# The embedding gate's projection as seven block products for each pair of row tiles, with its first weights asked for earlier

## The chip, the cores and the metric

The kernel runs on one core of a Trainium2 chip. The metric is the device time of one execution in microseconds (us); lower is better.

## What is computed

The program is two transformer blocks, one after the other, in fp32. The part that changes is the last step of the first block, where an embedding `p`, projected and normalised, is added to the hidden state `h` through a gate:

```python
h = h + 0.5 * swiglu(rms_norm(h, g_ffn2[i]), w_ffn2_gate[i], w_ffn2_up[i], w_ffn2_down[i])
gate = jax.nn.sigmoid(rms_norm(h, g_ple_in[i]) @ w_ple_gate[i] + b_ple_gate[i])
h = h + gate * rms_norm(p[i] @ w_ple_proj[i], g_ple_out[i])
...
h = h + mixer(rmsnorm(h, norm_mix_g[l]), w_in[l], w_uk[l], w_uv[l], w_up_a[l], w_up_b[l], w_o[l], pos, topk)
```

`h` is 512 tokens by 1024 features, `w_ple_gate` is 1024 by 1024. The second block begins with a norm of the new `h` (its 16 meta tokens ahead, so 528 columns).

## The kernel before

Everything is kept transposed: a feature is a partition, a token a column. The hidden state `h1` is 8 row tiles of 128 features by 512 tokens, `xnT` the normalised copy of it. Each engine has its own program, written out by hand, and they meet at semaphores; there is no scheduler. An engine does its instructions in the order of the code, and a wait holds back all that stands behind it.

The stage of the gate is `ple_sp`, `ple_pe`, `ple_act`, `ple_dve` and `ple_pool` (lines 1531 to 1580). Its parts:

- The norm (`norm_pe`, `norm_act`, `norm_dve`): the sum of squares on TensorE (L72), logarithm and exponential on ScalarE (L342, L344), then VectorE writes the eight rows of `xnT` (L350).
- `residual_sp` loads `w_ple_gate` in eight chunks of 128 output columns (512 KB, L372) into two slots of SBUF in turn, each when the products of its slot's last chunk are done (`w_used`).
- `residual_pe` (L385) does eight matmuls 128x128 by 128x512 for each chunk. The trace shows each fp32 matmul as two records, so 64 matmuls stand there as 128.
- ScalarE takes the sigmoid of each result (L1557), and squares the rows that are done for the next norm (L1551). VectorE multiplies the gate by the projected embedding `pproj` (L1573) and adds the term to the row (L1576). GpSimd adds up the squares (L321). TensorE then sums them (`norm_front_pe`, `norm_pe`, L72) and the second block begins.

Ahead of it runs the second feed-forward (`ffn_sp`, `ffn_pe`, `ffn_act`, `ffn_dve`). It already uses the scheme that the change brings to the gate: a product of two matrices cut into 2x2 blocks is made of seven block products (P1 to P7) in place of eight, of sums of weight blocks (S1 to S4, by `weight_sums`, L693 to L698) and sums of token blocks (L712 to L717), and VectorE puts the results together. There the weights of one matmul lie in three slots (`raw(m)`), loaded in turn (L558 for the last products, `w_ffn_down`, L648), and `ffn_sp` ends with a wait for the last product.

```python
for m in range(3, MATS):
    ...
    elif old >= 2 * FPAIRS:
        sp.wait_ge(d_prod, d_done(rnd, old - 2 * FPAIRS))
```

Of the kernel before, what the change touches and what calls it, by code (L numbers as in the profile page):

```python
# [198 lines left out]
def program(nc, I, out, dbg=None, stop=99):  # L199

    ctx = ExitStack()
    with ctx:
# [1333 lines left out]
        def ple_pe(pe):  # L1536
            norm_pe(pe, G1, SQ_FFN)
            tiles = count("pe", xn_ready)
            after("pe", xn_ready, KD)
            residual_pe(pe, KD, lambda a: xnT[:, a, 0:S1], row_ready=tiles)  # L1540
            norm_front_pe(pe, G2, SQ_PLE)

        def ple_act(act):
# [9 lines left out]
            for n in range(KD):  # L1553
                s, ready, use = ring.chunk()
                act.wait_ge(w_used[s], use + 1)
                act.wait_ge(pgate_free, n + 1)
                nc.scalar.activation(pgate[:, n % 2, :], PS[:, 4 + n % 2, :], ACT.Sigmoid,  # L1557
                                     bias=g["b_ple_gate"][:, n:n + 1]).then_inc(pgate_ready, 1)
                if n > 0:
                    squared(n - 1)  # L1560
# [4 lines left out]

        def ple_dve(dve):
            ring = rings["dve"]
            norm_dve(dve, G1, h1, g["g_ple_in"])
            with dve.Fori(0, KD // 2) as i:
                for k in range(2):  # L1570
                    dve.wait_ge(pgate_ready, i * 2 + (k + 1))
                    row = h1[:, ds(i * 2 + k, 1), :]
                    nc.vector.tensor_tensor(pterm[:, k:k + 1, :], pgate[:, k:k + 1, :],  # L1573
# [1965 lines left out]
```

## Time and profile of the kernel before

| | |
|---|---|
| device time, median of three runs | 2434.81 us (2432.96 to 2438.28) |
| the profiled execution's own time | 2434.41 us |
| its span in the trace | 2432.4 us |
| TensorE busy | 92% of the span |
| VectorE, ScalarE, GpSimd busy | 40%, 18%, 3% |
| granted TensorE clock, mean | 0.959 |
| the gate's products (L385 of this stage) | 1235.97 to 1293.90 us |

The span is what the trace covers; 2.0 us of the profiled execution's time lie outside it. All places below are microseconds from the start of the span. Nearly all of the span has TensorE busy until the second block's experts, where the DMA engines are full. A row of a timeline has start, length, engine, line, operation, what is written and read, and the count; in brackets stands how long the engine had been idle ahead of it, and who released it.

### The profile page before, as it was taken

What the parts mean: (1) busy time and instruction counts of PE and PEld (TensorE: products, weight loads), DVE (VectorE), ACT (ScalarE), POOL (GpSimd) and SP (SyncE); (2) the same over time, 40 slices, a digit from 0 to 9 for tenths busy, and PEclk for the clock granted to TensorE, in tenths of its full rate; (3) what the DMA queues carried; (4) which work ended last, traced back from release to release, by engine and by line L of the source; (5) the groups of instructions that cost most, each with busy time, mean ns of one, the idle gap of its engine ahead of it and who ended that gap; (6) DMA issues with size and microseconds to landing.
All of it is one profiled execution on the core that took longest, in us unless ns stands there. A gap on an engine that the chain in (4) does not pass through costs nothing.

```text
span 2432.4 us, 25942 instructions
## 1 busy us (share of the span) xinstructions
PE 2233.1 (92%) x10025; PEld 1522.6 (63%) x10025; DVE 966.8 (40%) x1936; ACT 444.5 (18%) x837; POOL 84.5 (3%) x112
## 2 busy tenths in 40 slices
PE   8999999998989999999999999998999687778786
PEld 6888888454764788887846886666875332222232
DVE  5455533223672454543432246756651410000014
ACT  2010100244352100100111114542113000000001
POOL 0000000000001000000010000100000000000000
PEclk9999999999999999999999999999999798998898
DMA  4132321310022322332123122000232699999996
GB/s 154 52 104 70 100 82 61 101 46 24 1 70 63 112 87 70 104 109 67 59 69 93 35 70 65 5 16 27 93 128 86 272 426 426 426 427 427 427 392 283
DMA packets 177160, 348.36 MB, mean 143 GB/s; under 512 B 18212, under 2 KB 147364, under 8 KB 156578
## 3 DMA queue, kind: packets, MB, share of 16 engines
q1 hardware_dynamic: 170912, 332.08, 36.9%
q0 software_dynamic: 5536, 12.71, 1.5%
q10 hardware_dynamic: 610, 2.17, 0.2%
q8 instruction: 69, 1.13, 0.2%
q14 instruction: 33, 0.27, 0.0%
HBM read 337.50 MB, written 16.45 MB: 146 GB/s over the span
## 4 chain that ended last, share of the span: by engine, by line
PE 75%; DMA 15%; DVE 4%; ACT 2%; issue 1%; DVEq 1%; SPq 1%; POOLq 0%; ACTq 0%
PE PS L617 19%; PE PS L648 11%; DMA M<-w 11%; PE PS L3228 7%; PE PS L72 7%; PE PS L2572 5%; PE PS L385 5%; DMA M<-w_ffn_up 3%; PE PS L2757 2%; PE PS L972 2%; PE PS L1741 1%; PE PS L999 1%; PE PS L942 1%; PE PS L1238 1%; PE PS L1259 1%
## 5 line engine op out<-in xcount | busy, mean ns | idle before, releaser
L617 PE MATMUL PS<-M 128*128 128x256 f32 x2464 | 542.3, 383 | 9.8 <-DMA M<-w_ffn_up 5.8
L617 PEld LDWEIGHTS PS<-M 128*128 128x128 f32 x2464 | 470.8, 192 | 82.2 <-DMA M<-w_ffn_up 13.3
L3228 PE MATMUL PS<-M 128*64 128x512 f32 x1536 | 366.0, 636 | 83.7 <-DMA M<-w 60.6
L3228 PEld LDWEIGHTS PS<-M 128*64 128x64 f32 x1536 | 114.3, 147 | 323.2 <-issue 221.8
L648 PE MATMUL PS<-M 128*128 128x256 f32 x1232 | 270.3, 381 | 5.0 <-DVE M L740 2.6
L648 PEld LDWEIGHTS PS<-M 128*128 128x128 f32 x1232 | 234.7, 191 | 42.5 <-issue 10.6
L72 PE MATMUL PS<-M 128*128 128x264 f32 (+1 forms) x710 | 171.4, 402 | 5.0 <-DVE M L350 3.7
L3318 DVE TENSOR_TENSOR M<-M,PS 128x512 f32<-128x512 f32 x16 | 11.0, 689 | 414.5 <-PE PS L3228 414.5
L743 DVE TENSOR_TENSOR M<-M,PS 128x256 f32<-128x256 f32 x220 | 92.7, 421 | 201.2 <-PE PS L617 197.1
L72 PEld LDWEIGHTS PS<-M 128*128 128x128 f32 x710 | 134.8, 192 | 35.9 <-issue 9.1
L2572 PE MATMUL PS<-M 128*128 128x264 f32 x616 | 140.5, 390 | 6.1 <-DVE M L2671 4.6
L2572 PEld LDWEIGHTS PS<-M 128*128 128x128 f32 x616 | 117.2, 192 | 29.1 <-DVE M L2671 5.1
L385 PE MATMUL PS<-M 128*128 128x512 f32 x256 | 113.3, 605 | 4.5 <-DMA M<-w_ple_gate 4.4
L693 DVE TENSOR_TENSOR M<-M 128x512 f32<-128x512 f32 (+1 forms) x68 | 46.7, 686 | 118.7 <-DMA M<-w_ffn_down 104.4
L385 PEld LDWEIGHTS PS<-M 128*128 128x128 f32 x256 | 49.6, 194 | 68.3 <-issue 65.6
L678 ACT ACTIVATE M<-M 128x256 f32<-128x256 f32 x66 | 27.5, 417 | 325.1 <-DVE M L743 325.1
L3297 ACT ACTIVATE M<-PS 128x1024 f32<-128x1024 f32 x16 | 16.4, 1024 | 349.6 <-PE PS L3228 349.6
L321 POOL TENSOR_TENSOR M<-M 128x512 f32<-128x512 f32 (+1 forms) x20 | 27.6, 1381 | 1054.3 <-ACT M L314 991.8
L2757 PE MATMUL PS<-M 128*128 128x512 f32 x128 | 56.7, 596 | 0.0
L972 PE MATMUL PS<-M 128*128 128x512 f32 x128 | 56.1, 595 | 0.0
L694 DVE TENSOR_TENSOR M<-M 128x512 f32<-128x512 f32 (+1 forms) x68 | 48.7, 716 | 0.0
L696 DVE TENSOR_TENSOR M<-M 128x512 f32<-128x512 f32 (+1 forms) x68 | 46.0, 676 | 6.3
(396 smaller groups left out, 2234.5 us busy)
## 6 DMA issues: line engine op xcount, KB each, us to landing
M<-w SPq DMA_DIRECT2D x128, 1024.0 KB, 19.8
M<-w SPq DMA_DIRECT2D x32, 2048.0 KB, 23.5
M<-w_ffn_gate SPq DMA_DIRECT2D x22, 1024.0 KB, 5.5
M<-w_ffn_up SPq DMA_DIRECT2D x22, 1024.0 KB, 5.3
M<-w_ffn_down SPq DMA_DIRECT2D x16, 1024.0 KB, 5.1
M<-w_in SPq DMA_DIRECT2D x13, 1024.0 KB, 5.3
M<-w_in SPq DMA_DIRECT2D x25, 512.0 KB, 3.9
M<-w_ffn_down SPq DMA_DIRECT2D x8, 768.0 KB, 4.5
```

Source lines behind the costliest of these rows:

```text
L72: last = nc.tensor.matmul(PS[lo:lo + m, bank + c, 0:self.n], lhsT, rhs[:, c * self.n:(c + 1) * self.n], start=start, stop=stop)
L385: last = nc.tensor.matmul(PS[:, 4 + k, :], slot(s, 0, tiles, P)[:, a, :], rhs(a), start=a == 0, stop=a == tiles - 1)
L617: last = nc.tensor.matmul(PS[:, 3 * half + BANK[p], 0:HALF], lhs[:, a, :], rhs[:, a, :], start=p in FIRST and a == 0, stop=p in LAST and a ...
L648: last = nc.tensor.matmul(down_bank(name), lhs[:, c, :], rhs[lo + c], start=q == 0 and c == 0, stop=q == len(DOWN_PARTS) - 1 and c == n - 1)
L693: nc.vector.tensor_tensor(wsum(m, "S1"), A(1, 0), A(1, 1), ALU.add).then_inc(weights_summed, 1)
L694: nc.vector.tensor_tensor(wsum(m, "S3"), A(0, 0), A(1, 0), ALU.subtract).then_inc(weights_summed, 1)
L696: nc.vector.tensor_tensor(wsum(m, "S2"), wsum(m, "S1"), A(0, 0), ALU.subtract).then_inc(weights_summed, 1)
L743: nc.vector.tensor_tensor(dest, a, b, ALU.add).then_inc(block_taken, 1)
L972: last = nc.tensor.matmul(PS[:, bank, :], slot(s, k * KD * P, KD, P)[:, a, :], xnT[:, a, 0:S1], start=a == 0, stop=a == KD - 1)
L2572: last = nc.tensor.matmul(gbank(c, BANK[p]), lhs[:, a, :], rhs[:, a, :], start=p in ("P1", "P6", "P5") and a == 0, stop=p in ("P2", "P4", ...
L2757: nc.tensor.matmul(PS[:, n % 2, :], ZT[:, a, lo:lo + P], WO[:, a, 512 * half:512 * half + 512], start=a == 0, stop=False)
L3228: last = nc.tensor.matmul(PS[ROWS * k:ROWS * k + ROWS, bank, :], wide[:, a * P + ROWS * k:a * P + ROWS * k + ROWS], weights(k), start=star ...
```

## The change

The eight output tiles become four pairs `j` of two tiles. One chunk of weights is now 1024 by 256 (1 MB), four chunks in all, still in two slots. For each pair there are seven products of four matmuls 128x128 by 128x256 (P1, P5, P6, P2, P7, P3, P4), P1 and P2 of the first two pairs ahead of all. VectorE makes four sums of weight blocks for each pair, four sums of token blocks once, and takes five results out of PSUM for each pair (U2, U3, C11, C01, C10); ScalarE copies P1 out and takes the sigmoid of the four quarters. Pair 1's weight sums stand behind U2 of pair 0, those of pairs 2 and 3 behind the last take of the pair two before. The multiplication by `pproj` and the addition to the row stay as they were, one for each of the eight rows. P4 of each pair is followed by a drain of TensorE, which frees the slot. The first chunk is asked for in `ffn_sp`, after the feed-forward's third last chunk of products; for that, the feed-forward's three slots are numbered another way. The second chunk is asked for at the start of `ple_sp`, ahead of the two tables, the third and fourth when a slot comes free.

```diff
         def raw(m):
-            return at(WORK0 + 5120 + 2048 * m if m < 3 else WS0 + 2048 * (m % 3), 8, 2 * P)
+            return at(WORK0 + 5120 + 2048 * m if m < 3 else WS0 + 2048 * ((m + 2) % 3), 8, 2 * P)
...
+            if rnd == 1:
+                sp.wait_ge(d_prod, d_done(rnd, len(DOWN_CHUNKS) - 3))
+                s, ready, use = ring.chunk()
+                sp.wait_ge(w_used[s], use)
+                sp.dma_start(slot(s, 0, KD, 2 * P), wcols("w_ple_gate", 0, 2 * P)).then_inc(w_ready[s], 16)
             sp.wait_ge(d_prod, d_done(rnd, len(DOWN_CHUNKS) - 1))
...
+        Q_PRODUCTS = ("P1", "P5", "P6", "P2", "P7", "P3", "P4")
+        Q_EARLY = [(0, "P1"), (1, "P1"), (0, "P2"), (1, "P2")]
+        Q_ORDER = Q_EARLY + [(j, name) for j in range(DPAIRS) for name in Q_PRODUCTS if (j, name) not in Q_EARLY]
+        q_prod, q_took, q_act, q_wsum, q_tok = d_s, d_x, d_p, d_c, d_av
+        def q_bank(j, name):
+            return PS[:, 3 * (j % 2) + {"P1": 0, "P2": 0, "P6": 1, "P7": 1, "P4": 1, "P5": 2, "P3": 2}[name], 0:HALF]
...
         def ple_sp(sp):
-            sp.dma_start(cos2, I["c_cos2"]).then_inc(tables_in, 16)
-            sp.dma_start(sin2, I["c_sin2"]).then_inc(tables_in, 16)
-            residual_sp(sp, "w_ple_gate", KD)
+            for j in range(1, DPAIRS):
+                s, ready, use = ring.chunk()
+                sp.wait_ge(w_used[s], use)
+                sp.dma_start(slot(s, 0, KD, 2 * P), wcols("w_ple_gate", 2 * P * j, 2 * P)).then_inc(w_ready[s], 16)
+                if j == 1:
+                    sp.dma_start(cos2, I["c_cos2"]).then_inc(tables_in, 16)
+                    sp.dma_start(sin2, I["c_sin2"]).then_inc(tables_in, 16)
...
         def ple_pe(pe):
-            residual_pe(pe, KD, lambda a: xnT[:, a, 0:S1], row_ready=tiles)
+            for j, name in Q_ORDER:
+                s, ready, use = places[j]
...
+                elif name == "P7":
+                    pe.wait_ge(q_took, q_taken(j, "U2"))
+                elif name == "P4":
+                    pe.wait_ge(q_took, q_taken(j, "U3"))
+                elif name == "P3":
+                    pe.wait_ge(q_took, q_taken(j, "C11"))
...
+                for a in range(4):
+                    last = nc.tensor.matmul(q_bank(j, name), lhs[:, a, :], rhs[:, a, :],
...
+                if name == "P4":
+                    pe.drain().then_inc(w_used[s], 1)
...
         def ple_dve(dve):
+            def weights_may_be_summed(j):
+                s, ready, use = places[j]
+                dve.wait_ge(w_ready[s], ready)
+                if j >= 2:
+                    dve.wait_ge(q_prod, q_done(j - 2, "P3"))
...
+            gate_weight_sums(0)
             norm_dve(dve, G1, h1, g["g_ple_in"])
...
+            for j in range(DPAIRS):
+                dve.wait_ge(q_act, q_acted(j, "P1"))
+                done(j, "P6")
+                taken(QU2, first, q_bank(j, "P6"))
+                if j == 0:
+                    gate_weight_sums(1)
+                done(j, "P7")
+                taken(QU3, first, q_bank(j, "P7"))
...
+                dve.drain()
+                taken(QC[:, 0, :], QU3, q_bank(j, "P5"))
+                done(j, "P3")
+                taken(QC[:, 1, :], QU2, q_bank(j, "P3"))
+                done(j, "P4")
+                taken(QC[:, 2, :], first, q_bank(j, "P4"))
+                if j + 2 < DPAIRS:
+                    gate_weight_sums(j + 2)
+                for mt, name in ((0, "C01"), (1, "C10")):
+                    dve.wait_ge(q_act, q_acted(j, name))
...
+                    nc.vector.tensor_tensor(pterm[:, mt, :], pgate[:, j % 2, mt, :], pproj[:, 2 * j + mt, :], ALU.mult)
                     dve.drain()
+                    nc.vector.tensor_tensor(row, row, pterm[:, mt, :], ALU.add).then_inc(acc_free, 1)
```

VectorE, the stage of the gate, before: behind the norm's rows (L350) a loop of two rows, run four times, of a product (L1573) and an addition (L1576).

```order
L350 SCALAR_TENSOR_TENSOR M<-M 128x512 x7
L1573 ISA [waits pgate_ready]
L1573 TENSOR_TENSOR M<-M 128x512
L1576 ISA
L1576 TENSOR_TENSOR M<-M 128x512
L1571 REGISTER_ALU
L1573 ISA [waits pgate_ready]
L1573 TENSOR_TENSOR M<-M 128x512
L1576 ISA
L1576 TENSOR_TENSOR M<-M 128x512
```

The same engine after the change, from U3 of pair 0 (L1700 are the takes, L1676 weight sums, here those of pair 2, L1733 and L1735 the product and addition of a row; d_s counts products, d_p what ScalarE did, w_ready0 is the load into slot 0).

```order
L1700 TENSOR_TENSOR M<-M,PS 128x256 [waits d_s]
L1700 TENSOR_TENSOR M<-M,PS 128x256
L1700 TENSOR_TENSOR M<-M,PS 128x256 [waits d_s] x2
L1676 TENSOR_TENSOR M<-M 128x512 [waits d_s,w_ready0]
L1676 TENSOR_TENSOR M<-M 128x512 x3
L1733 TENSOR_TENSOR M<-M 128x512 [waits d_p]
L1735 TENSOR_TENSOR M<-M 128x512
L1733 TENSOR_TENSOR M<-M 128x512 [waits d_p]
L1735 TENSOR_TENSOR M<-M 128x512
L1700 TENSOR_TENSOR M<-M,PS 128x256 [waits d_s,d_p]
```

Between the last take of pair 0 and the first take of pair 1 (the last row) there now stand four weight sums with a wait for a load, and the two rows.

SyncE, which asks for the loads, before: the tables, and then a loop of two chunks of 128 columns.

```order
L558 DMA M<-w_ffn_down 128x6x256 [waits d_prod]
L1532 DMA M<-c_cos 128x528 [waits d_prod]
L1533 DMA M<-c_sin 128x528
L368 UNCONDITIONAL_BRANCH
L368 ISA
L372 ISA [waits w_used0]
L372 DMA M<-w_ple_gate 128x8x128
L372 ISA [waits w_used1]
L372 DMA M<-w_ple_gate 128x8x128
```

The same after the change: one chunk of 256 columns in the feed-forward (L565), three in the gate's stage (L1581).

```order
L558 DMA M<-w_ffn_down 128x6x256 [waits d_prod]
L565 DMA M<-w_ple_gate 128x8x256 [waits w_used0,d_prod]
L1581 DMA M<-w_ple_gate 128x8x256 [waits w_used1,d_prod]
L1583 DMA M<-c_cos 128x528
L1584 DMA M<-c_sin 128x528
L1581 DMA M<-w_ple_gate 128x8x256 [waits w_used0]
L1581 DMA M<-w_ple_gate 128x8x256 [waits w_used1]
```

The third and fourth chunk wait for a slot (w_used0, w_used1), which TensorE frees behind P4 of pairs 0 and 1.

## Rows read from the trace of the kernel before

**Rows 1.** Chain of waits that ended last: start, length, what.

```profile
1207.68 21.17 PE PS L648 x98
...
1230.02 5.72 DMA M<-w_ple_gate
...
1235.97 57.95 PE PS L385 x128
...
1293.93 0.69 ACT M L1557
1294.62 0.54 ACT M L1551
...
1295.21 3.13 PE PS L72 x12
```

**Rows 2.** Timeline of the norm ahead of the gate's products.

```profile
1231.60 0.69 ACT L342 ACTIVATE M<-PS,M 128x512 f32<-128x512 f32 x1 [1.64 <-PE PS L72]
...
1234.30 5.39 DVE L350 SCALAR_TENSOR_TENSOR M<-M 128x512 f32<-128x512 f32 x8 [5.00 <-ACT M L344]
...
1235.97 57.93 PE L385 MATMUL PS<-M 128*128 128x512 f32 x128 [4.40 <-DMA M<-w_ple_gate]
```

**Rows 3.** Stretches: length, busy time and count by engine, granted clock (PEclk), DMA.

```profile
core 0: us, PE busy (x) PEld busy (x) DVE busy (x) ACT busy (x) POOL busy (x), PEclk, DMA share, GB/s
1100.00:1140.00 40.00, 40.00 (x184) 33.88 (x183) 12.90 (x26) 1.79 (x3) 0.00 (x0) 1.00 0.30 99
...
1239.00:1240.00 1.00, 1.00 (x2) 0.34 (x1) 0.69 (x2) 0.00 (x0) 0.00 (x0) 0.50 0.00 0
...
1241.00:1242.00 1.00, 1.00 (x3) 0.53 (x2) 0.00 (x0) 0.00 (x0) 0.00 (x0) 0.74 0.00 0
```

**Rows 4.** Groups by line, feed-forward's last products: busy us, mean ns of one record.

```profile
L648 PE MATMUL PS<-M 128*128 128x256 f32 x613 | 136.3, 383 | 3.8 <-DVE M L806 2.4 <-DVE M L740 1.3
```

**Rows 5.** The loads of w_ffn_down (1 MB), and VectorE, which waits for one.

```profile
DMA to landing us min/median/max: 4.3/5.0/5.8
...
M<-w_ffn_down SPq DMA_DIRECT2D x16, 1024.0 KB, 5.1
...
1126.40 0.69 DVE L693 TENSOR_TENSOR M<-M 128x512 f32<-128x512 f32 x1 [10.28 <-DMA M<-w_ffn_down]
```

**Rows 6.** Timeline: weight sums and takes on VectorE, and TensorE waiting for one.

```profile
1189.14 0.69 DVE L693 TENSOR_TENSOR M<-M 128x512 f32<-128x512 f32 x1 [0.16 <-PE PS L648]
...
1191.92 0.42 DVE L788 SCALAR_TENSOR_TENSOR M<-PS,M 128x256 f32<-128x256 f32 x1
1192.25 0.41 DVE L806 COPY M<-PS 128x256 f32<-128x256 f32 x1
1192.76 0.42 DVE L809 TENSOR_TENSOR M<-M,PS 128x256 f32<-128x256 f32 x1
1192.82 14.01 PE L648 MATMUL PS<-M 128*128 128x256 f32 x56 [2.44 <-DVE M L806]
```

**Rows 7.** Timeline of the gate's stage: rows on VectorE alone, and beside GpSimd.

```profile
1246.72 0.69 DVE L1573 TENSOR_TENSOR M<-M 128x512 f32<-128x512 f32 x1 [7.03 <-ACT M L1557]
...
1260.90 1.40 POOL L321 TENSOR_TENSOR M<-M 128x528 f32<-128x528 f32 x1 [39.89 <-ACT M L1551]
...
1261.34 1.51 DVE L1576 TENSOR_TENSOR M<-M 128x512 f32 x1 [0.20 <-issue]
```

**Rows 8.** Stretches behind other idle times of TensorE: clock at half, back, half again.

```profile
802.00:805.00 3.00, 2.93 (x7) 2.41 (x8) 3.00 (x5) 0.44 (x1) 0.00 (x0) 0.50 0.96 324
...
808.00:809.00 1.00, 1.00 (x6) 0.87 (x6) 1.00 (x1) 0.26 (x1) 0.00 (x0) 0.98 1.11 350
...
1194.00:1195.00 1.00, 1.00 (x3) 0.75 (x3) 0.91 (x4) 0.00 (x0) 0.00 (x0) 0.50 0.11 36
1197.00:1198.00 1.00, 1.00 (x5) 0.83 (x5) 0.91 (x3) 0.00 (x0) 0.00 (x0) 0.92 0.00 0
```

**Rows 9.** Timeline: the feed-forward's start, token sums of 1024 elements, next norm's start.

```profile
802.07 20.23 PE L617 MATMUL PS<-M 128*128 128x256 f32 x79 [3.64 <-DVE M L350]
...
806.66 1.23 DVE L712 TENSOR_TENSOR M<-M 128x1024 f32<-128x1024 f32 x1
...
1301.99 33.30 PE L72 MATMUL PS<-M 128*128 128x264 f32 x141 [3.67 <-DVE M L350]
```

More of the change, by code:

```diff
@@ new lines, in program, with q_raw, q_sum @@
+        Q_SUM_NO = {"S1": 1, "S2": 2, "S3": 3, "S4": 4}
+        Q_TOK_NO = {0: 1, 1: 2, 2: 3, 3: 4}
+        QB_ = [[xnT[:, 4 * k:4 * k + 4, HALF * n:HALF * n + HALF] for n in range(2)] for k in range(2)]
+        def q_raw(s, mt, k):
+            return slot(s, 0, KD, 2 * P)[:, 4 * k:4 * k + 4, mt * P:(mt + 1) * P]
+        def q_sum(j, name):
+            return at(WORK0 + 1056 + 2048 * (j % 2) + 512 * (Q_SUM_NO[name] - 1), 4, P)
+        def q_bank(j, name):
+            return PS[:, 3 * (j % 2) + {"P1": 0, "P2": 0, "P6": 1, "P7": 1, "P4": 1, "P5": 2, "P3": 2}[name], 0:HALF]
@@ L1536, in ple_pe @@
         def ple_pe(pe):
+            ring = rings["pe"]
             norm_pe(pe, G1, SQ_FFN)
@@ L1547, in ple_act, with first_copied, gate @@
             rows = after("act", acc_free, KD) - KD
+            for j in range(DPAIRS):
+                ring.chunk()
+            def first_copied(j):
+                act.wait_ge(q_prod, q_done(j, "P1"))
+                if j >= 2:
+                    act.wait_ge(q_took, q_taken(j - 2, "C10"))
+                nc.scalar.activation(QP1[:, j % 2, :], q_bank(j, "P1"), ACT.Copy).then_inc(q_act, 1)
+            def gate(j, mt, n, source):
+                nc.scalar.activation(pgate[:, j % 2, mt, HALF * n:HALF * n + HALF], source, ACT.Sigmoid,
+                                     bias=g["b_ple_gate"][:, 2 * j + mt:2 * j + mt + 1]).then_inc(q_act, 1)
             def squared(n):
@@ L1551, in squared @@
                 nc.scalar.activation(SQ_PLE[:, n, :], hT[:, n, :], ACT.Square).then_inc(sq_ready, 1)
[L1553 to L1560, printed above, removed]
+            first_copied(0)
@@ new lines, in ple_act @@
+            first_copied(1)
+            for j in range(DPAIRS):
+                if j >= 2:
+                    first_copied(j)
+                act.wait_ge(q_prod, q_done(j, "P2"))
+                if j >= 2:
+                    act.wait_ge(acc_free, 2 + rows + 2 * j - 2)
+                gate(j, 0, 0, q_bank(j, "P2"))
+                for k, (name, mt, n) in enumerate((("C11", 1, 1), ("C01", 0, 1), ("C10", 1, 0))):
+                    act.wait_ge(q_took, q_taken(j, name))
+                    gate(j, mt, n, QC[:, k, :])
+                    if j > 0 and k < 2:
+                        squared(2 * j - 2 + k)
@@ L1561, in ple_act @@
+            squared(2 * DPAIRS - 2)
             nc.scalar.preload_act_table_set(LN)
-        pgate_free, = sems("pgate_free")
-        credits += [(pgate_free, 2)]
         def ple_dve(dve):
             ring = rings["dve"]
-            norm_dve(dve, G1, h1, g["g_ple_in"])
[L1569 to L1573, printed above, removed]
-                                            pproj[:, ds(i * 2 + k, 1), :], ALU.mult).then_inc(pgate_free, 1)
+            places = [ring.chunk() for j in range(DPAIRS)]
@@ new lines, in ple_dve @@
+            token_sum(1, QB_[1][1], QCOMB[:, 0])
+            token_sum(2, QB_[1][1], QB_[0][1])
+            dve.drain()
+            token_sum(3, QB_[1][0], QCOMB[:, 1])
+            for j in range(DPAIRS):
+                dve.wait_ge(q_act, q_acted(j, "P1"))
+                done(j, "P6")
+                first = QP1[:, j % 2, :]
+                taken(QU2, first, q_bank(j, "P6"))
[3 more added lines that the diff above has]
+                taken(QU3, first, q_bank(j, "P7"))
+                if j > 0:
+                    dve.wait_ge(q_act, q_acted(j - 1, "C10"))
+                dve.drain()
+                taken(QC[:, 0, :], QU3, q_bank(j, "P5"))
[7 more added lines that the diff above has]
+                    dve.wait_ge(q_act, q_acted(j, name))
+                    row = h1[:, 2 * j + mt, :]
+                    nc.vector.tensor_tensor(pterm[:, mt, :], pgate[:, j % 2, mt, :], pproj[:, 2 * j + mt, :], ALU.mult)
```

69 lines of the change are left out of this document (64 added, 5 removed).

## The prediction

> **What bounds the kernel now.** I read the chain of waits first. Around the gate it lies on TensorE: the feed-forward's last products, 5.7 us in which the first chunk of `w_ple_gate` is on its way, 57.95 us of gate products, then one sigmoid and one square on ScalarE before the next norm's sums begin at 1295.21 [rows 1]. So TensorE's own time counts in full here, and whatever holds TensorE up counts too. VectorE and ScalarE have long waits. The timeline of the norm shows what else is late at the start: VectorE writes the first row of `xnT` at 1234.30, TensorE starts at 1235.97 [rows 2]. The stretches show that TensorE starts at half its clock and is back at the full one (2.4 GHz) at about 1241.5 [rows 3]. All behind this stage needs the new `h`, so what is won or lost here goes through to the end one for one.
>
> **The change, part by part** (the terms of the sum in bold; + is slower).
>
> *Products.* Before there are 128 records in 57.95 us, of which 5.5 us at half clock cost 2.75 and the last record's end some 0.2, so 55.0 us at full clock, 0.43 each. A record of 256 columns takes 0.217 us at full clock (184 in 40.0 us [rows 3]). After, 4 pairs x 7 products x 4 matmuls x 2 records = 224 records, 48.7 us. **-6.3**. One product is 8 records, 1.74 us.
>
> *The first load.* It is asked for about 21 us before the last feed-forward product ends (the 98 records behind 1207.68 are the last two chunks [rows 1]) and is there long before the norm. What is late next is the first row of `xnT`: 1234.30 + 0.69 = 1234.99 [rows 2], and some 0.2 for the hand-over, so TensorE starts at about 1235.2 and not at 1235.97. **-0.8**. The later rows come every 0.67 us, faster than a matmul at half clock (0.85), and do not hold it up. The idle time shrinks from 4.4 to 3.6 us; one of 3.64 us elsewhere still has the clock at half behind it [rows 8, 9], so I give nothing back for the clock. The second chunk is asked for as early as the tables were and is needed 3.4 us after the start, so it is hidden; the tables move back by one issue and nobody here wants them. The weight sums of pair 0 (2.8 us) fit into the 5.0 us that VectorE is idle before L350 [rows 2]. The token sums take 1.23 us each [rows 9]; behind the rows (1234.30 + 5.39 = 1239.7) the first is there at 1241, the fourth at 1244.9. TensorE first does four early products (6.95 us and 2.85 for half clock, to 1245.0), so they cost nothing; uncovered they would cost 1.2 each.
>
> *ScalarE's extra work*: copies and quarter sigmoids are beside other work, each has a whole product's time.
>
> *The takes.* A take is 0.42 us, a start behind a drain 0.51 after the last [rows 6]. A record is 0.38 us long and the next starts after 0.217 [rows 3, 4], so handing over to VectorE loses 0.17 beside 0.05 and 0.15 us for the signals. In pair 0 P7 stands right behind P6 and must wait for U2, which reads the same bank: 0.17 + 0.05 + 0.42 + 0.15, **+0.8**. In each pair P3 stands right behind P7 and adds to the bank that C11 must have read, and C11 needs U3, which needs P7: 0.17 + 0.05 + 0.51 + 0.42 + 0.15 = 1.3, in pairs 1 to 3 **+3.9**. In pair 0 VectorE has put the weight sums of pair 1 in between; they take 2.78 us from first start to next start (1189.14 to 1191.92 [rows 6]) against P7's 1.74 and hand-overs, so P3 waits 0.6 more, **+1.9**.
>
> *The loads of pairs 2 and 3.* This is the large term. The slot comes free only behind P4 of pair j, then the load of pair j+2 is issued, and VectorE, right behind its last take of pair j, waits for just this load: it must do the four sums, then two rows, and only then U2 of pair j+1, for which P7 of that pair waits. From the end of P4(j) to P7(j+1): 0.17 + 0.05, the load 5.1 (1 MB with rows of 256 columns, [rows 5]), sums 2.78, two rows 2.78 (a product and an addition each, with the sums' spacing; 0.69 for one [rows 7]), U2 and the hand-over 0.57: 11.45 us. TensorE has P5 and P6 of pair 1 to do (3.5 us), then stands: **+8.0**. Behind P4 of pair 1 it has P1, P5, P6 and P2 of pair 2 (7.0): **+4.5**. Behind pair 2 there is no load, VectorE needs 3.6 us against 7.0, nothing. The same order is seen in the feed-forward: VectorE waited 10.28 us for a load [rows 5], and TensorE stood 2.44 us for a copy that stood behind weight sums [rows 6]. There three slots keep the load ahead; here two do not.
>
> *The clock.* Behind idle times of 2.44 to 4.4 us TensorE runs at half clock, in the gate and at 802 for 5.5 to 6 us after its restart, once (behind 2.44 us) for 3.3 us only [rows 3, 8]. I take 5.7 us behind both long waits, of which 1.3 are idle before P3: 4.4 us of work at half, which costs 2.2, twice. **+4.4**.
>
> *Drain.* No row shows TensorE's drain here. Between nothing (the next product needs nothing of it) and a record's overlap and two hand-overs (0.4), I take 0.2 behind P4 of pair 2; behind pairs 0 and 1 it lies in the waits. **+0.2**.
>
> *The end.* Before, 1.3 us pass from the last record (1293.9) to the next norm's sums (1295.21 [rows 1]). After: C10 0.05 + 0.42, product 0.69 + 0.1, addition 0.69, square of row 6 0.63, signals 0.1, so 2.7. Row 7 is squared 1.7 us later, under the sums of 2.1 us that go first. **+1.4**. GpSimd's addition of row 5's square ends before, but it may run beside a VectorE operation, which then takes 1.51 and not 0.69 [rows 7]: up to +0.8, in the range only.
>
> Sum: -6.3 - 0.8 + 0.8 + 3.9 + 1.9 + 8.0 + 4.5 + 4.4 + 0.2 + 1.4 = +18.0. The profiled execution took 2434.4 (the median is 2434.8, 0.4 above); 2434.4 + 18.0 = **2452.4 us**, 0.7% slower. The saving on the products is had in full, and what two uncovered loads cost (8.0 + 4.5 + 4.4) is nearly three times that.
>
> A load's price from a page: the Trainium skill (DMA: Bandwidth & Descriptors, Anatomy of one DMA) gives 2.0 us plus bytes by 436 GB/s for another kind of queue, an estimate of 4.4 us for 1 MB. The trace has 5.1 for the same transfer, so the row decides; by the page the sum would be 16.6, the time 2451.0.
>
> **Bounds.** The load: 4.3 to 5.8 [rows 5], twice, -1.6 to +1.4. The clock: half for 3.3 us only, -1.2 twice; at half until 5.7 us after P3's restart, since that wait interrupts the work, +2.8 twice. Start of the stage at full clock after all: -2.8. Drains 0 to +0.4 more, GpSimd +0.8. Ends worked out together: 2446 to 2460.
>
> **Rivals.**
> *A. The load is hidden, and the kernel is not slower.* With two slots one would say that each load has the other pair's products (12 us) to hide under. If VectorE reached U2 in time, the waits of 8.0 and 4.5 shrink to 0.8 and nothing, and both falls of the clock (4.4) go: 18.0 - 7.2 - 4.5 - 4.4 = +1.9, 2436.3 us, within 0.2% (about what a measurement of this kernel can tell from no change). With the clock full at the start too (-2.8) 2433.5, and with the waits for the takes gone as well (-5.8) 2427.7. It decides at the point where load, sums and rows (5.1 + 2.78 + 2.78 = 10.7 us) are shorter than TensorE's products before P7 (3.5 and 7.0). For it: the loads themselves fit. Against it: the order of VectorE, which puts the wait for the load ahead of U2, and it can't overtake. 5%, a fifth of it (1% in all) faster by over 0.2%. The Trainium skill (Trainium Kernel Development and Optimization, Best Practices) says to double-buffer to overlap DMA with compute; that is this rival. Rows 5 and 6 show the overlap failing where an engine in order waits for the next load before it serves this product.
> *B. The clock stays low.* Each of pairs 1 and 2 has a long wait, one product and then a wait of 1.3 us. If this keeps TensorE at half clock until P4, the path to the next load gets 2.8 us longer, twice: 2458. For it: an idle time of 2.44 us was enough to bring the half clock [rows 6, 8], though work went on behind it. Against: each restart in the trace was back within 6 us. 20%.
> *C. Short.* The load takes 4.3, the clock is low for 3.3 us only: 18.0 - 1.6 - 2.4 = 14, and 2448.4; with a full clock at the start 2446. 10%.
>
> **How the numbers follow.** My forecast 65%, B 20%, C 10%, A 5%. The likeliest is 2452.4. The range from C's lower end to B with the bounds of drain and GpSimd, 2446 to 2460, leaves out A and some of the upper tail. Slower by over 0.2% (above 2439.7): 95%; within: 4%; faster: 1%.
>
> **What would show it.** Right: TensorE starts the gate at 1235.2; a wait of some 8 us before P7 of pair 1 and of 4 to 5 before P7 of pair 2, released by VectorE; VectorE itself waits about 5 us twice for `w_ple_gate`; four waits of 1.3 to 1.9 us before P3; clock 0.5 behind the long waits; the next norm's sums begin near 1313 and not 1295. Wrong: if VectorE never waits for `w_ple_gate` behind the takes, A holds; if the clock is at half from 1268 through to 1279, B.

## The result and the profile of the changed kernel

The changed kernel is slower: 2454.28 us (median of four runs, 2450.19 to 2455.29) against 2434.35 us, a ratio of 1.0067 with a 95% interval of 1.0045 to 1.009. Its profiled execution took 2454.78 us, with a span of 2452.9 us against 2432.4.

The timeline of TensorE over the stage (start, length, what; in brackets the idle time ahead and who ended it) answers [rows 2]:

```profile
1227.99 2.84 PE L72 MATMUL PS<-M 128*128 128x512 f32 x6
...
1234.47 13.30 PE L1619 MATMUL PS<-M 128*128 128x256 f32 x48 [3.63 <-DVE M L350]
...
1248.35 1.99 PE L1619 MATMUL PS<-M 128*128 128x256 f32 x8 [0.58 <-DVE M L1700]
...
1251.96 3.72 PE L1619 MATMUL PS<-M 128*128 128x256 f32 x16 [1.62 <-DVE M L1700]
...
1255.94 3.69 PE L1619 MATMUL PS<-M 128*128 128x256 f32 x16 [0.26 <-issue]
...
1267.11 3.73 PE L1619 MATMUL PS<-M 128*128 128x256 f32 x8 [7.47 <-DVE M L1700]
...
1271.86 3.72 PE L1619 MATMUL PS<-M 128*128 128x256 f32 x16 [1.02 <-DVE M L1700]
...
1275.84 7.14 PE L1619 MATMUL PS<-M 128*128 128x256 f32 x32 [0.26 <-issue]
...
1286.61 2.73 PE L1619 MATMUL PS<-M 128*128 128x256 f32 x8 [3.63 <-DVE M L1700]
...
1290.36 5.77 PE L1619 MATMUL PS<-M 128*128 128x256 f32 x16 [1.02 <-DVE M L1700]
...
1296.55 8.87 PE L1619 MATMUL PS<-M 128*128 128x256 f32 x40 [0.41 <-issue]
...
1313.39 3.11 PE L72 MATMUL PS<-M 128*128 128x264 f32 x12 [3.23 <-ACT M L1647]
```

The row of 7.47 us is P7 of pair 1, that of 3.63 is P7 of pair 2. A product is 8 records, 1.99 us at full clock from first start to last end; at 1267.11 it takes 3.73. What VectorE and SyncE did in the first long wait, from the timeline:

```profile
1255.72 0.42 DVE L1700 TENSOR_TENSOR M<-M,PS 128x256 f32<-128x256 f32 x1 [1.30 <-PE PS L1619]
1255.76 0.38 SPq L1581 DMA_DIRECT2D M<-w_ple_gate  x1
...
1261.12 2.87 DVE L1676 TENSOR_TENSOR M<-M 128x512 f32<-128x512 f32 x4 [4.98 <-DMA M<-w_ple_gate]
1263.90 0.69 DVE L1733 TENSOR_TENSOR M<-M 128x512 f32<-128x512 f32 x1
1264.66 0.69 DVE L1735 TENSOR_TENSOR M<-M 128x512 f32<-128x512 f32 x1
1265.27 0.69 DVE L1733 TENSOR_TENSOR M<-M 128x512 f32<-128x512 f32 x1
1266.03 0.69 DVE L1735 TENSOR_TENSOR M<-M 128x512 f32<-128x512 f32 x1
1266.64 0.42 DVE L1700 TENSOR_TENSOR M<-M,PS 128x256 f32<-128x256 f32 x1
```

VectorE takes C10 of pair 0 and waits 4.98 us for the load that was issued at that moment (1255.76). It then sums weights (L1676), does two rows, and only then takes U2 (the last row), for which TensorE waits.

The part ahead of the gate differs by some us from trace to trace. So I compare the **stage**: from the start of the first norm's sums (L72 x6) to the second block's first projection. Before, it is 1301.99 - 1228.72 = 73.3 us; after, 1320.18 - 1227.99 = 92.2. So 18.9 of the 20.5 us between the spans are in the stage, 2.3 come behind it, and 0.7 go the other way ahead of it.

### The profile page after: what moved, and what is told of

Its sections match the earlier page's. It is cut to its first block, busy times and chain, and to the rows that moved or that the text cites. A ratio compares the mean times of both kernels' runs of the same rounds, so it can differ in the third digit from the quotient of the medians.

```text
span 2452.9 us, 26137 instructions
## 1 busy us (share of the span) xinstructions
PE 2230.5 (91%) x10121; PEld 1543.5 (63%) x10121; DVE 985.7 (40%) x1976; ACT 448.3 (18%) x849; POOL 83.6 (3%) x112
## 4 chain that ended last, share of the span: by engine, by line
PE 74%; DMA 16%; DVE 5%; ACT 2%; issue 1%; DVEq 1%; PEldq 0%; SPq 0%; POOLq 0%; ACTq 0%; PEld 0%
PE PS L622 19%; PE PS L653 11%; DMA M<-w 11%; PE PS L3386 7%; PE PS L72 7%; PE PS L2730 5%; DMA M<-w_ffn_up 3%; PE PS L2915 2%; PE PS L385 2%; PE PS L977 2%; PE PS L1619 2%; PE PS L1899 1%; PE PS L1004 1%; PE PS L1243 1%; PE PS L947 1%
## 5 line engine op out<-in xcount | busy, mean ns | idle before, releaser
L622 PE MATMUL PS<-M 128*128 128x256 f32 x2464 | 541.6, 382 | 11.0 <-DVE M L350 7.3
L653 PE MATMUL PS<-M 128*128 128x256 f32 x1232 | 270.6, 381 | 4.9 <-DVE M L745 2.5
L72 PE MATMUL PS<-M 128*128 128x264 f32 (+1 forms) x710 | 171.6, 402 | 6.9 <-DVE M L350 3.7
L72 PEld LDWEIGHTS PS<-M 128*128 128x128 f32 x710 | 135.6, 193 | 37.4 <-issue 9.1
L698 DVE TENSOR_TENSOR M<-M 128x512 f32<-128x512 f32 (+1 forms) x68 | 47.3, 696 | 119.4 <-DMA M<-w_ffn_down 119.1
L3455 ACT ACTIVATE M<-PS 128x1024 f32<-128x1024 f32 x16 | 16.4, 1024 | 352.7 <-PE PS L3386 352.7
L1619 PE MATMUL PS<-M 128*128 128x256 f32 x224 | 58.4, 422 | 20.9 <-DVE M L1700 16.4
L2915 PE MATMUL PS<-M 128*128 128x512 f32 x128 | 56.7, 596 | 0.0
L977 PE MATMUL PS<-M 128*128 128x512 f32 x128 | 56.1, 595 | 0.0
L385 PE MATMUL PS<-M 128*128 128x512 f32 x128 | 55.4, 593 | 0.1
L701 DVE TENSOR_TENSOR M<-M 128x512 f32<-128x512 f32 (+1 forms) x68 | 46.0, 676 | 6.3
```

Source lines behind the costliest of these rows:

```text
L72: last = nc.tensor.matmul(PS[lo:lo + m, bank + c, 0:self.n], lhsT, rhs[:, c * self.n:(c + 1) * self.n], start=start, stop=stop)
L385: last = nc.tensor.matmul(PS[:, 4 + k, :], slot(s, 0, tiles, P)[:, a, :], rhs(a), start=a == 0, stop=a == tiles - 1)
L622: last = nc.tensor.matmul(PS[:, 3 * half + BANK[p], 0:HALF], lhs[:, a, :], rhs[:, a, :], start=p in FIRST and a == 0, stop=p in LAST and a ...
L653: last = nc.tensor.matmul(down_bank(name), lhs[:, c, :], rhs[lo + c], start=q == 0 and c == 0, stop=q == len(DOWN_PARTS) - 1 and c == n - 1)
L698: nc.vector.tensor_tensor(wsum(m, "S1"), A(1, 0), A(1, 1), ALU.add).then_inc(weights_summed, 1)
L701: nc.vector.tensor_tensor(wsum(m, "S2"), wsum(m, "S1"), A(0, 0), ALU.subtract).then_inc(weights_summed, 1)
```

## The experiments

The last column of this table is read from the one trace of each kernel; the kernel before, profiled again beside them, had a stage of 72.5 us and a median of 2433.62 us (twelve executions).

| kernel | time, median us | before, same chip | ratio, 95% interval | stage us |
|---|---|---|---|---|
| changed, first trace | 2454.28 | 2434.35 | 1.0045 to 1.009 | 92.2 |
| changed, again | 2454.56 | 2436.63 | 1.005 to 1.0095 | 95.7 |
| rows_first | 2453.2 | 2430.29 | 1.0058 to 1.0115 | 85.0 |
| four_slots | 2444.46 | 2430.29 | 1.0034 to 1.0065 | 80.1 |
| new_order | 2453.51 | 2430.29 | 1.0054 to 1.011 | 85.7 |
| kept_busy | 2455.82 | 2430.29 | 1.0066 to 1.0122 | 90.6 |
| early_only | 2435.94 | 2431.74 | 0.9994 to 1.0024 | 72.6 |
| not_early | 2454.3 | 2431.74 | 1.0053 to 1.0113 | 95.9 |
| four_and_sums | 2442.45 | 2431.74 | 1.0022 to 1.0055 | 78.0 |
| all_three | 2437.03 | 2431.74 | 0.9997 to 1.0028 | 74.8 |
| last_plain | 2437.32 | 2433.55 | 0.9978 to 1.0012 | 72.0 |
| c10_first | 2433.93 | 2433.55 | 0.9981 to 1.0015 | 73.5 |

The times of two lines of the table can't be compared with each other, since the kernel before took 2430.29 to 2436.63 us beside them; the ratios can. Of the changes to the changed kernel only all_three, last_plain and c10_first have an interval that lies clear of its own (1.0045 to 1.009). For the others, what is read below stands on the stage of one trace each, and the time doesn't show it.

### The rows ahead of the weight sums

```diff
                 taken(QC[:, 2, :], first, q_bank(j, "P4"))
-                if j + 2 < DPAIRS:
-                    gate_weight_sums(j + 2)
                 for mt, name in ((0, "C01"), (1, "C10")):
...
                     nc.vector.tensor_tensor(row, row, pterm[:, mt, :], ALU.add).then_inc(acc_free, 1)
+                if j + 2 < DPAIRS:
+                    gate_weight_sums(j + 2)
```

> The changed kernel with one thing moved: VectorE does the two rows of pair j (product and addition) ahead of the weight sums of pair j+2, not behind them. Theory W (VectorE waits in order for a load that only starts behind P4, and the takes stand behind it): the rows (2.8 us) go under the wait for the load, so P4 to P7 of the next pair shrinks from 11.5 to 8.7 us, the wait before P7 of pair 1 from 7.5 to about 4.8, that of pair 2 from 3.6 to about 1 with no half clock behind it (2.8): 5.6 + 2.8 less than the changed kernel's 2454.3, about 2446. Rival S (the price lies in the scheme, its takes before each P3): no change, 2454. Rival C (the clock alone, falling whatever the waits): no change in the clock, 2449.

The stage is 7.2 us shorter (8.4 expected). TensorE's timeline has the two waits for P7 (the first two rows here):

```profile
1256.35 3.62 PE L1619 MATMUL PS<-M 128*128 128x256 f32 x8 [4.36 <-DVE M L1700]
...
1273.15 1.99 PE L1619 MATMUL PS<-M 128*128 128x256 f32 x8 [1.02 <-DVE M L1700]
...
1297.00 4.62 PE L72 MATMUL PS<-M 128*128 128x264 f32 x12 [3.23 <-ACT M L1647]
```

7.47 became 4.36 and 3.63 became 1.02: 3.1 and 2.6 us less, for the rows' 2.8. P7 of pair 2 now takes 1.99 us and not 2.73. So the order of VectorE sets these waits, as theory W says; S and C are out for them. The last row shows where 1.5 us came back: the sums of the next norm now run in part at half clock (4.62 us for 3.11). The time did not follow the stage: the ratio is 1.0086, no better than the changed kernel's 1.0067; this is taken up below.

### A place for each chunk

```diff
+        Q_PLACE = [at(WS0, KD, 2 * P), at(WS0 + 3072, KD, 2 * P), at(WORK0 + 26624, KD, 2 * P), at(WORK0 + 24320, KD, 2 * P)]
...
             for j in range(1, DPAIRS):
-                s, ready, use = ring.chunk()
-                sp.wait_ge(w_used[s], use)
+                if j == 1:
+                    s, ready, use = ring.chunk()
+                    sp.wait_ge(w_used[s], use)
...
-                if name == "P4":
+                if name == "P4" and j < 2:
                     pe.drain().then_inc(w_used[s], 1)
```

> The changed kernel with a place of its own for each of the four chunks, so that chunks 2 and 3 are loaded at the start of the stage; the order of every engine stays (the drains behind P4 of pairs 2 and 3 go). Theory W: the two waits of 5 us of VectorE for w_ple_gate vanish; before P7 of pair 1 TensorE still waits for sums and rows, 6.8 - 3.5 = 3.3 us, before P7 of pair 2 not at all: about 12 to 14 us off, 2441 to 2442. Rival S: at most 2 off, 2452. Rival C: 8 off, clock still at half in pairs 1 and 2, 2446.

The stage is 12.1 us shorter, as W had it; the ratio, 1.005 (1.0034 to 1.0065), is lower than the changed kernel's 1.0067, but the intervals overlap. Since the new places lie where the second block keeps its small weights, SyncE also waits for the last product ahead of those loads. That cost nothing here: they are issued 2.6 us behind the last product (1295.96), as in the changed kernel (1312.78). VectorE no longer waits for `w_ple_gate`, and the longest wait for a take in TensorE's timeline is P7 of pair 1, 2.40 us (3.3 expected):

```profile
1259.36 1.99 PE L1630 MATMUL PS<-M 128*128 128x256 f32 x8 [2.40 <-DVE M L1711]
...
1266.35 8.87 PE L1630 MATMUL PS<-M 128*128 128x256 f32 x40 [0.26 <-issue]
...
1296.58 5.65 PE L72 MATMUL PS<-M 128*128 128x264 f32 x12 [3.23 <-ACT M L1658]
```

The 40 records at 1266.35 are P1, P5, P6, P2 and P7 of pair 2 without a break: no wait for a load. And the clock stays up: P7 of pair 1 takes 1.99 us behind 2.40 us of idle time.

### Another order of the products

```diff
-        Q_PRODUCTS = ("P1", "P5", "P6", "P2", "P7", "P3", "P4")
+        Q_PRODUCTS = ("P1", "P6", "P5", "P7", "P2", "P4", "P3")
```

> The changed kernel with another order of products in a pair: P1, P6, P5, P7, P2, P4, P3, so that another product lies between each take and the one that waits for it. Two slots and VectorE's order stay. Theory W with the takes as I priced them: the waits of 1.0 to 1.6 us before P3 go (3.9 + 1.2), the one before P7 of pair 0 too (0.6); the load of the next chunk starts one product earlier, so the wait before P7 of pair 1 shrinks by 1.7; that of pair 2 stays, and so does the clock: about 7.4 off, 2447. Rival S: over 12 off, 2442 or less.

The stage is 6.5 us shorter (7.4 expected). Its timeline of TensorE, the waits in pairs 1 and 2 and the end:

```profile
1260.51 3.51 PE L1619 MATMUL PS<-M 128*128 128x256 f32 x8 [5.41 <-DVE M L1700]
1264.53 1.99 PE L1619 MATMUL PS<-M 128*128 128x256 f32 x8 [0.51 <-DVE M L1700]
...
1277.54 6.98 PE L1619 MATMUL PS<-M 128*128 128x256 f32 x24 [3.62 <-DVE M L1700]
...
1303.82 4.62 PE L72 MATMUL PS<-M 128*128 128x264 f32 x12 [4.18 <-ACT M L1647]
```

The waits before P3 are gone from pairs 2 and 3; in pairs 0 and 1 one of 0.51 us before P4 is left. The wait before P7 of pair 1 is 5.41 us, 2.1 less than 7.47 (1.7 less expected), that of pair 2 still 3.62. The end got longer: two takes now stand behind the last product, the wait there is 4.18 us and not 3.23, and the sums behind it take 4.62 us and not 3.11. The takes are a real, smaller part of the price; rival S, which gave them most of it, is out.

### TensorE kept busy in the two waits

The 24 added matmuls (L1602) compute nothing that is used.

```diff
                 elif name == "P7":
+                    for n in range({1: 16, 2: 8}.get(j, 0)):
+                        nc.tensor.matmul(PS[:, 7, 0:HALF], ones, QB_[0][0][:, 0, :], start=True, stop=True)
                     pe.wait_ge(q_took, q_taken(j, "U2"))
```

> The changed kernel with matmuls added into a PSUM bank that nobody reads, 16 ahead of P7 of pair 1 and 8 ahead of P7 of pair 2, which fill the two long waits. Theory W with the clock as priced: the granted clock stays at the full level, P7, P3 and P4 of pairs 1 and 2 run at full speed, 4.5 us off, 2449.8. If the half clock costs nothing on the path: 2454. Rival B (the clock is the larger part): over 8 off.

The forecast of 4.5 us off did not come: the ratio is 1.0094. The clock did stay up, and P7, P3 and P4 got back to full speed. The stretches of the changed kernel (length, busy time and count by engine, then the granted clock ahead of the last two columns) have it at half in the first wait, in P7 behind it, and in P7 to P4 of pair 2:

```profile
1264.00:1267.00 3.00, 0.00 (x0) 0.00 (x0) 2.85 (x5) 0.00 (x0) 0.00 (x0) 0.50 0.00 0
1268.00:1270.00 2.00, 2.00 (x6) 1.55 (x6) 0.00 (x0) 0.00 (x0) 0.00 (x0) 0.50 0.00 0
...
1288.00:1294.00 6.00, 4.98 (x13) 3.44 (x12) 0.84 (x2) 1.04 (x2) 1.30 (x1) 0.50 0.00 0
```

The same places in this kernel, and one in the next norm's sums:

```profile
1264.00:1268.00 4.00, 2.97 (x14) 2.29 (x14) 0.84 (x2) 1.04 (x2) 0.00 (x0) 1.00 0.00 0
...
1283.00:1290.00 7.00, 5.71 (x26) 4.42 (x25) 1.86 (x5) 2.23 (x5) 2.05 (x2) 1.00 0.00 0
...
1306.00:1308.00 2.00, 1.53 (x4) 1.23 (x5) 1.03 (x2) 1.97 (x3) 0.00 (x0) 0.50 0.62 83
```

P7 of pair 1 is 1.74 us shorter, P7 of pair 2 0.74, P3 and P4 of pair 2 2.05: 4.5 us, the figure of the forecast. But the stage is only 1.6 us shorter. This kernel falls to half (the third row, 1306) in the 3.23 us of waiting at the end of the stage, and the next norm's sums pay for it, as its timeline shows (the second row is where the stage ends):

```profile
1306.47 5.65 PE L72 MATMUL PS<-M 128*128 128x264 f32 x12 [3.23 <-ACT M L1649]
1315.79 0.78 PE L72 MATMUL PS<-M 128*128 128x264 f32 x1 [3.68 <-DVE M L350]
```

The same sums take 5.65 us against 3.11. The load of pair 3 also held VectorE longer here (5.7 us for 4.6), that of pair 2 less (4.3 for 5.0). The clock's price in the two waits is as worked out. That filling them made the clock fall at the end is not shown: rows_first and four_slots fill nothing, and their sums run at half in part too, behind the same wait of 3.23 us.

### The early load alone, and the changed kernel without it

The kernel before with its first chunk asked for early (and the second ahead of the tables):

```diff
             if rnd == 1:
+                sp.wait_ge(d_prod, d_done(rnd, len(DOWN_CHUNKS) - 3))
+                s, ready, use = ring.chunk()
+                sp.wait_ge(w_used[s], use)
+                sp.dma_start(slot(s, 0, KD, P), wcols("w_ple_gate", 0, P)).then_inc(w_ready[s], 16)
```

> The kernel before with eight products as it has them, and only the first chunk (512 KB) asked for inside the feed-forward, the second ahead of the tables. Theory: the products start when the first row of xnT is there, 0.8 us sooner, the clock is at half there as before: 2433.6, hardly to be told from no change. Rival: the shorter idle time saves the half clock too (2.8 more), 2430.8.

The gate starts 6.5 us behind the first norm's sums, 7.25 in the kernel before's first trace, but 6.6 in its second, where the load was quicker. So the early load is worth 0.1 to 0.8 us there, and the time says nothing (0.9994 to 1.0024). The half clock is not saved: the 128 records take 58.04 us, 57.93 in the kernel before.

> The changed kernel with its first chunk asked for behind the feed-forward's last product, as before. The weight sums of pair 0 stand ahead of the norm's rows on VectorE and now wait for the load (some 5.3 us from 1228.1), so the rows start 2.7 to 3.8 us later and all behind them too: 2457 to 2458. Rival (the early load only saves what it saves in the kernel before): 0.8 us, 2455.1.

In the changed kernel, the lines of `ffn_sp` are taken out and `ple_sp` asks for the first chunk. The stage is 3.7 us longer than in the changed kernel's first trace, but only 0.2 longer than in its second. In its timeline VectorE's rows of the norm (L350) stand behind weight sums that wait for the load:

```profile
1229.90 2.86 DVE L1671 TENSOR_TENSOR M<-M 128x512 f32<-128x512 f32 x4 [4.91 <-DMA M<-w_ple_gate]
...
1232.68 5.38 DVE L350 SCALAR_TENSOR_TENSOR M<-M 128x512 f32<-128x512 f32 x8
...
1233.57 6.80 PE L1614 MATMUL PS<-M 128*128 128x256 f32 x23 [6.31 <-DVE M L350]
```

TensorE is idle for 6.31 us and not 3.63, so the gate starts 2.7 us later, the low end of the forecast; that is the early load's worth in the changed kernel. The other parts of the 3.7 lie elsewhere: the first 48 records take 12.20 us and not 13.30, and P3 and P4 of pair 1 ran at half clock (6.02 us and not 3.72), as in the second trace of the changed kernel. The time (1.0053 to 1.0113) can't be told from the changed kernel's.

### What a repaired version gives

Four places, and the next pair's weight sums behind U2 of each pair, as the changed kernel has it in pair 0:

```diff
-                if j == 0:
-                    gate_weight_sums(1)
+                if j + 1 < DPAIRS:
+                    gate_weight_sums(j + 1)
```

> Four places for the chunks, and the weight sums of pair j+1 behind U2 of pair j for every j, as the changed kernel has it for pair 0 only; the order of products stays. Theory W: no wait for a load, before P7 of pair 1 about 0.5 us, before P3 1.9 us in pairs 0 to 2 (sums in between) and 1.3 in pair 3, clock full behind the start: -6.3 - 0.8 + 0.8 + 5.7 + 1.3 + 0.5 + 0.5 + 1.4 = +3.1 against the kernel before, 2438. Rival S: 2450 or more.

The stage is 78.0, 4.7 us over the kernel before (3.1 expected); the sums at the end run in part at half clock (4.57 us for 3.11), which is most of the rest. With the other order of products too:

> Four places, the weight sums of the next pair behind U2, and the products in the order P1, P6, P5, P7, P2, P4, P3. Theory W: only pair 0 waits for its takes (0.8), the drains of two pairs 0.5, the end 1.9 (two takes behind the last product): -6.3 - 0.8 + 0.8 + 0.5 + 1.9 = -3.9 against the kernel before, 2430.5, just faster than both kernels. Rival S: slower than the kernel before.

The time can't be told from that of the kernel before (0.9997 to 1.0028), where I expected one just faster. The stage is 74.8 and not the 69.4 that I expected. Its timeline shows why:

```profile
1231.88 14.91 PE L1630 MATMUL PS<-M 128*128 128x256 f32 x56 [3.63 <-DVE M L350]
1247.30 1.99 PE L1630 MATMUL PS<-M 128*128 128x256 f32 x8 [0.51 <-DVE M L1711]
1249.56 5.42 PE L1630 MATMUL PS<-M 128*128 128x256 f32 x24 [0.26 <-issue]
1255.76 1.99 PE L1630 MATMUL PS<-M 128*128 128x256 f32 x8 [0.79 <-DVE M L1711]
1258.87 1.99 PE L1630 MATMUL PS<-M 128*128 128x256 f32 x8 [1.11 <-DVE M L1711]
1261.12 26.75 PE L1630 MATMUL PS<-M 128*128 128x256 f32 x120 [0.26 <-issue]
1292.05 4.45 PE L72 MATMUL PS<-M 128*128 128x264 f32 x12 [4.18 <-ACT M L1658]
```

The 120 records without a break are the last 15 products, 0.22 us each: the scheme can run at full rate. But pairs 0 and 1 still wait 0.51, 0.79 and 1.11 us. Between the last product and the sums lie 4.18 us against 1.3 in [rows 1], and the sums behind take 4.45 us for 3.11: 4.2 us lost at the end alone.

To see whether the end holds the rest, the last pair was done as eight products again, with sigmoids of whole rows out of PSUM:

```diff
+            for mt in range(2):
+                for a in range(KD):
+                    last = nc.tensor.matmul(PS[:, 6 + mt, :], Q_PLACE[3][:, a, mt * P:(mt + 1) * P], xnT[:, a, 0:S1],
+                                            start=a == 0, stop=a == KD - 1)
+                last.then_inc(q_prod, 1)
             norm_front_pe(pe, G2, SQ_PLE)
```

> The kernel of the last experiment before this (four places, weight sums behind U2, other order of products), with the last pair done as eight block products, that is as in the kernel before: 16 matmuls of 512 columns, sigmoid of whole rows from PSUM, no takes. Theory: what is left of the gain goes at the end of the stage, where the seven-product pair has two takes, quarter sigmoids and two row operations between the last product and the next norm's sums (4.2 us against 1.3). So: products 1.5 us longer, wait before the sums 1.3 us again, and the sums at full clock (1.3 less): the stage from the first norm's sums to the second block's first projection 1.3 to 2.7 us shorter than that kernel's 74.8, at or a little under the 72.5 to 73.3 of the kernel before; the time is the same as the kernel before within what the clock's phases of the second block leave (some 5 us either way). Rival (the rest of the gain is lost in the waits of pairs 0 and 1, not at the end): the stage is 1.5 us longer.

The end of the stage in its timeline:

```profile
1276.08 13.90 PE L1639 MATMUL PS<-M 128*128 128x512 f32 x32
1291.29 3.11 PE L72 MATMUL PS<-M 128*128 128x264 f32 x12 [1.31 <-ACT M L1664]
```

The wait is 1.31 us again and the sums take 3.11: the stage is 2.8 us shorter, 72.0, the shortest of all, and 0.5 to 1.3 under the kernel before. The rival, by which nothing was to be had at the end and the stage would be 1.5 us longer, is out; the three waits of pairs 0 and 1 are still there. The other experiment at the end has VectorE take C10 ahead of C01, and ScalarE take the sigmoids in that order:

```diff
-                done(j, "P3")
-                taken(QC[:, 1, :], QU2, q_bank(j, "P3"))
                 done(j, "P4")
-                taken(QC[:, 2, :], first, q_bank(j, "P4"))
+                taken(QC[:, 1, :], first, q_bank(j, "P4"))
+                done(j, "P3")
+                taken(QC[:, 2, :], QU2, q_bank(j, "P3"))
```

> The kernel with four places, sums behind U2 and the other order of products, with one thing changed: VectorE takes C10 (behind P4) ahead of C01 (behind P3, the pair's last product), and ScalarE takes the sigmoids in that order. Theory: one take (0.34 to 0.47 us) and the sigmoid queued ahead (0.5 us) leave the path at the end, the wait before the next norm's sums is 3.2 us and not 4.2; elsewhere nothing. The stage 1.0 us shorter, 73.8; time within 0.2% of the kernel before. Rival: row 6's product is late for another reason (GpSimd's additions), no change.

The wait went from 4.18 to 3.23 and the stage from 74.8 to 73.5. Neither kernel can be told from the one before by its time (0.9978 to 1.0012 and 0.9981 to 1.0015). No version beats it by a time that can be measured.

### Why times and stages part

> The kernel before, unchanged, on the chip of these runs, with a trace of its own. In the traces of the first eight experiments the part ahead of the gate is up to 8 us shorter and the part behind it 2 to 11 us longer than in the first trace of the kernel before. If that is the chip and not the kernels, this trace shows it too: the gate's products start 3 to 8 us earlier than at 1235.97, from their first record to the second block's first projection it is 66 us as before, and what follows is 1132 to 1140 us and not 1130.4. If the kernels do it (the new stage leaves the clock or the queues in another state), it stays at 1130.4.

> The changed kernel, unchanged, beside the one before. From the gate's first record to the second block's first projection 85.7 us as in its first trace, and 18 to 22 us more than the kernel before in time. If the part behind the stage varies by the phase of the clock, it is anywhere between 1132 and 1141 us here as in the other.

From the second block's first projection to the end the traces have 1130.4 and 1130.6 us (the kernel before, twice), 1132.7 and 1132.4 (changed, twice), but 1140.5 in rows_first, 1141.1 in new_order, 1137.7 in early_only. The code there is the same. Two stretches at the same distance from the second block's start, first in rows_first, then in the kernel before (length, busy and count by engine, granted clock before the last two numbers):

```profile
1511.00:1521.00 10.00, 8.20 (x32) 5.33 (x31) 3.93 (x9) 4.04 (x9) 0.24 (x1) 0.56 0.00 0
1619.00:1641.00 22.00, 21.76 (x80) 14.47 (x80) 9.46 (x36) 6.15 (x20) 0.58 (x2) 0.50 0.00 1
```

```profile
1508.00:1518.00 10.00, 8.26 (x50) 6.10 (x52) 4.84 (x10) 5.88 (x10) 1.03 (x2) 1.00 0.01 2
1616.00:1638.00 22.00, 20.34 (x119) 13.07 (x120) 13.39 (x44) 7.91 (x24) 0.29 (x1) 0.90 0.00 1
```

TensorE ran 32 and 80 records where it ran 50 and 119 in the other kernel, at half its clock. The same two places (206 to 216 and 314 to 336 us behind the second block's start) sort all fourteen traces:

| traces | clock at 206 to 216 | clock at 314 to 336 | behind the stage, us |
|---|---|---|---|
| both kernels, twice each; all_three, not_early | 1.00 | 0.87 to 0.90 | 1130.4 to 1132.7 |
| c10_first | 0.66 | 1.00 | 1131.0 |
| four_and_sums | 0.55 | 0.79 | 1137.2 |
| early_only, kept_busy, four_slots, rows_first, new_order, last_plain | 0.51 to 0.66 | 0.50 to 0.53 | 1137.7 to 1142.3 |

So the clock of the second stretch goes with the 5 to 12 us. The executions without a trace say the same of the spread of one kernel: of the twelve of before_again the shortest took 2425.39 us at a mean granted clock of 0.962, the longest 2442.03 us at 0.955, and the four above 2438 us all have 0.956 or less. (The expectation of before_again, that the part behind the stage would be longer on this chip, was wrong for its trace: what lies ahead of the gate was 8.4 us shorter with the same kernel, what is behind stayed at 1130.6.)

What decides whether those stretches fall stays open, and with it whether a kernel can bring it on. The four executions of rows_first (2447.67 to 2455.21 us, clock 0.954 to 0.958) are all longer than the kernel before on that chip and the 12.5 us of its stage together (2442.8), and those of new_order (2451.3 to 2455.14, 0.954 to 0.956) likewise. So it is not shown that either of these orders makes the whole kernel faster. For the changed kernel's verdict it does not matter: in both its traces and in both of the kernel before the second stretch has the same clock (0.88 to 0.90), and 18.9 us stand in the stage.

The second trace of the changed kernel has a stage 3.5 us longer than its first, so it missed its expectation too (89.2 us from the gate's first record to the second block, for 85.7). Its load of pair 2 took VectorE 6.37 us of waiting and not 4.98, and P3 and P4 of pair 1 ran at half clock too, 5.78 us and not 3.72: here the mechanism of rival B did happen, in one pair. The stages of the second pair of traces differ by 23.2 us, where the first pair has 18.9. VectorE's timeline there:

```profile
1260.37 2.86 DVE L1676 TENSOR_TENSOR M<-M 128x512 f32<-128x512 f32 x4 [6.37 <-DMA M<-w_ple_gate]
```

## Why the prediction was right

It gave 2452.4 us and 0.7% slower; measured were 2454.3 and 0.7%. The mechanism is the one that was forecast: TensorE stood 7.47 and 3.63 us before P7 of pairs 1 and 2 behind VectorE's two waits for `w_ple_gate`, and the changes to that order and to the slots moved these waits as they should. That the whole came within 2 us is in part luck, since one kernel's executions spread over some 10 us (2449.38 to 2459.85) and one term below was right only as a sum. Step by step, against the trace of the changed kernel:

- *Products.* The 40 records in a row behind 1296.55 take 8.87 us, 0.217 each with the last one's end: as taken from [rows 3].
- *The start.* Forecast 6.5 us behind the first norm's sums, measured 1234.47 - 1227.99 = 6.48. The clock was at half there, as forecast from idle times of 3.6 us; it came back at 1239.9, 5.5 us after the start.
- *The takes.* Idle 0.58 us before P7 of pair 0 and 1.62 before P3 of pair 0, 1.02 before each later P3. With the 0.17 us that a record's overlap is worth, 0.75, 1.8 and 1.2, for 0.8, 1.9 and 1.3. The drain behind P4 of pair 2 shows as 0.41, with the overlap 0.58, for 0.2. The prediction's hand-overs of 0.05 and 0.15 us stand in no row; around U2 of pair 0 they were 0.10 and 0.06.
- *The loads.* From the end of P4 to P7 of the next pair 11.4 and 11.0 us, for 11.45. The load took 5.3 and 4.9 us, for 5.1. The trace agrees with the row of [rows 5] and not with the estimate of 4.4 us from the Trainium skill (DMA: Bandwidth & Descriptors, Anatomy of one DMA), whose figures are for another kind of queue. One piece of the prediction's evidence was weaker than it said: VectorE's wait of 10.28 us [rows 5] did not hold TensorE, which was busy for all of 1100 to 1140 [rows 3].
- *The clock.* 1.74 us in pair 1 and 2.79 in pair 2 are 4.5, for 4.4. The sum was right, its parts were not: behind the first wait the clock was back after some 3.6 us, and in pair 2 it fell only at 1288, behind the restart, and lasted until 1294.5. I had one length for both. That the sum fits is luck: in the second trace the same term is 6.6 us (3.85 in pair 1, 2.79 in pair 2).
- *The end.* 3.23 us, for 2.7. The product of row 6 took 1.35 us beside GpSimd, 0.7 more than alone; I had left this case in the range only ([rows 7]). The 0.5 us here are the most of what the stage missed (18.9 for 18.0).
- *Behind the stage* I had nothing, and the trace has 2.3 us; ahead of it, -0.7.

Rival A fell with VectorE's waits (9.6 us in two waits for `w_ple_gate`). Its statement, that two slots hide the load, fails as the prediction said, since the engine that waits for the next load serves the running product too; without these waits four_slots had a stage 12.1 us shorter, and with the order alone rows_first had 7.2. Rival B's mechanism, the half clock through to P4, was there in pair 1 in the second trace of the changed kernel and in not_early, and not in the first trace (back at 1270.7); these traces are too few to judge its 20%.

Where I erred behind the prediction: for all_three I expected a stage of 69.4 us and got 74.8. The step that failed is the end: I priced it at 1.9 us more than before, it was 2.9, and it brought a half clock that costs 1.3. Three small waits in pairs 0 and 1 cost 2.9 us with the overlaps, for 0.8. That is 4.4 of the 5.4 us; the rest is not taken apart.

## What to carry to other kernels

Before an engine with a fixed order waits for the next load, look at what stands behind that wait on it, and who needs that now: two slots did not hide the load here, because the takes of the running products stood behind the wait. A scheme that saves matmuls by sums pays at its ends, in the wait for the first operands and in the takes behind the last product; where the products take only some 50 us, this can be all of the saving. And where repeated times of one kernel spread by more than the effect, compare the length of the stage in the traces, and do not claim for the whole what only the stage shows.
